# A hybrid attention and convolution layer: c as eight columns spread by TensorE, and a new order behind the first phase

**Trace summary.** The page is one execution under the profiler, slowest core; times in us unless marked ns, Lnnn a source line. Parts: engine busy times, 40 slices in busy tenths (PEclk is TensorE's granted clock), DMA queues, the critical chain, the costliest instruction groups (busy, mean ns, idle before and its releaser), DMA issues.

```text
span 401.7 us, 7240 instructions; the slowest of 8 cores (393.6 to 401.7 us)
## 1 busy us (share of the span) xinstructions
PE 355.2 (88%) x2818; PEld 318.0 (79%) x2818; DVE 251.1 (63%) x436; ACT 211.2 (53%) x361; POOL 91.4 (23%) x44
## 2 busy tenths in 40 slices
PE   0599996997989999999889999988999995999991
PEld 0499896986888778877668798887999885999881
DVE  2677775744653246484786446779841998567657
ACT  2364757756643444544564067777844753245521
POOL 0022124102922024224131022032322220003600
PEclk9999999799999999999999999988999998799997
DMA  7989999604789999995743493654792868155002
GB/s 182 332 271 293 325 315 343 246 2 158 286 248 331 307 314 270 266 324 153 235 160 108 147 308 114 210 209 158 205 277 100 318 152 291 47 171 203 2 0 104
DMA packets 23992, 85.20 MB, mean 212 GB/s; under 512 B 2276, under 2 KB 3092, under 8 KB 23832
## 3 DMA queue, kind: packets, MB, share of 16 engines
q1 hardware_dynamic: 23816, 84.69, 65.7%
q10 hardware_dynamic: 144, 0.06, 0.2%
HBM read 83.67 MB, written 1.08 MB: 211 GB/s over the span
## 4 chain that ended last, share of the span: by engine, by line
PE 51%; DMA 20%; DVE 14%; ACT 6%; issue 5%; SPq 2%; POOL 1%; DVEq 0%; ACTq 0%
PE acc L597 10%; PE acc L602 10%; PE acc L599 9%; DMA w_raw<-in_w_all 8%; DMA flow<-in_x_t 5%; PE score L700 3%; PE score L914 3%; DMA flow<-in_x 2%; PE outp L752 2%; DVE w_lo L461 2%; PE acc L649 2%; PE acc L868 2%; DMA lse_d<-k 2%; DVE k L1138 1%; PE outp L914 1%
## 5 line engine op out<-in xcount | busy, mean ns | idle before, releaser
L461 POOL TENSOR_TENSOR w_lo<-w_raw,w_hi 128x1024 fp32r<-128x1024 f32 x31 | 79.8, 2579 | 239.3 <-ACT w_hi L934 239.3
L934 ACT CAST w_hi<-w_raw 128x1024 fp32r<-128x1024 f32 x84 | 87.2, 1048 | 54.8 <-DMA w_raw<-in_w_all 30.5
L461 DVE TENSOR_TENSOR w_lo<-w_raw,w_hi 128x1024 fp32r<-128x1024 f32 x53 | 75.5, 1431 | 47.7 <-ACT w_hi L934 47.1
L597 PE MATMUL acc<-h_hi,w_hi 128*128 128x256 f32 (+2 forms) x432 | 67.6, 301 | 6.9 <-ACTq L1012 3.5
L597 PEld LDWEIGHTS acc<-h_hi,w_hi 128*128 128x128 f32 x432 | 57.9, 197 | 17.3 <-issue 11.2
L602 PE MATMUL acc<-h_hi,w_lo 128*128 128x256 f32 (+2 forms) x432 | 62.4, 287 | 1.2 <-DVE w_lo L461 1.0
L599 PE MATMUL acc<-h_lo,w_hi 128*128 128x256 f32 (+2 forms) x432 | 63.1, 290 | 0.0
L602 PEld LDWEIGHTS acc<-h_hi,w_lo 128*128 128x128 f32 x432 | 57.2, 194 | 1.6 <-DVE w_lo L461 1.2
L599 PEld LDWEIGHTS acc<-h_lo,w_hi 128*128 128x128 f32 x432 | 58.2, 197 | 0.0
L940 ACT ACTIVATE prob<-prob,neg_m 128x128 f32<-128x128 f32 (+2 forms) x24 | 10.9, 456 | 49.8 <-DVE neg_m L1212 49.8
L586 POOL CAST h_lo<-lr 128x384 fp32r<-128x384 f32 x8 | 11.1, 1387 | 50.8 <-DVE lr L1138 50.8
(11 more groups left out here) (194 smaller groups left out, 599.7 us busy)
## 6 DMA issues: line engine op xcount, KB each, us to landing
w_raw<-in_w_all SPq DMA_DIRECT2D x40, 1024.0 KB, 7.7
flow<-in_x_t SPq DMA_DIRECT2D x16, 512.0 KB, 6.7
flow<-in_x SPq DMA_DIRECT2D x16, 512.0 KB, 6.1
wide<-in_w_ada_t SPq DMA_DIRECT2D x12, 512.0 KB, 10.5
flow<-in_w_ada_t SPq DMA_DIRECT2D x12, 512.0 KB, 5.5
w_raw<-in_w_all SPq DMA_DIRECT2D x8, 512.0 KB, 8.7
xr<-in_xt_ext SPq DMA_DIRECT2D x8, 384.0 KB, 6.3
wide<-in_x_own SPq DMA_DIRECT2D x1, 1024.0 KB, 10.9
```

The lines of the kernel that those rows point to most:

```text
L461: tt_op(raw_tile(t, w_lo), raw_tile(t, w_raw), hi_tile(t).bitcast(F32), ALU.subtract).then_inc(done, 1)
L597: nc.tensor.matmul(to, w[0](k), x[0](k), start=(first and k == 0), stop=False, skip_group_check=True)
L934: nc.scalar.copy(hi_tile(t), raw_tile(t, w_raw)).then_inc(hi_done, 1)
```

**Timings so far.**

- time, median of 3 runs: 406.22 us (405.61 to 407.68)
- the profiled execution's own time: 403.5 us
- its span, slowest core (core 3): 401.7 us; cores 393.6 to 401.7 us
- TensorE busy: 355.2 us, 88%; granted clock 0.965 of full
- VectorE, ScalarE, GpSimd busy: 251.1, 211.2, 91.4 us
- read from memory: 83.67 MB

**Computes.**

```python
c_act = silu(c)                                     # c: (1, 1024)
shift, scale, gate = split(c_act @ w_ada + b_ada)   # 3 x 1024
h = x * (1 + scale) + shift                         # 2048 x 1024
q, k, v, z_attn, u_x, g_b, g_c, z_conv, g_mix_a, g_mix_b = split(h @ w_in + b_in)
# three groups of 4 heads: window/dilation 128/1, 512/4, 2048/16, linear bias, softmax; each gives o_g and lse_g
mix_w  = softmax(stack(lses), axis=groups)
y_attn = (sum_g(mix_w * o) * silu(z_attn)) @ w_proj_attn
y_conv = (g_b * conv3(g_c * u_x) * silu(z_conv)) @ w_proj_conv
merged = sigmoid(g_mix_a) * y_attn + sigmoid(g_mix_b) * y_conv
out    = LayerNorm(alpha * x + gate * (merged @ w_out + b_out))
```

**Modification.** c is no longer loaded as a row broadcast to 128 partitions. It comes as 8 more columns of `cols`, becomes silu(c) there, and eight TensorE products of a broadcast column with the identity spread it to all partitions in PSUM; VectorE and ScalarE copy half of it each to `c_row`. `cols` goes first in SyncE's queue, the identity is loaded by itself, and the first shift weights go ahead of x. Tile 0 is rounded by VectorE. Tiles `kt` are loaded ahead of the first projection's; seven rounded tiles in place of five, and the tiles behind the twelfth are rounded only when the first phase's results have been read. The pairs stand 1.5 fills apart in place of 2; the probabilities have four buffers in place of three; the log-sum-exp item stands at fill 36 in place of 43, the gate in an item of its own at 41, the mixing at fills 49 to 51 in place of 53 to 55, o3 at 28 in place of 26.

```diff
+PROB_ROOM = 4
-T_LAG, V_LAG = 3, 5
+T_LAG, V_LAG, V_LAG_PAIR, X_LAG = 3, 5, 4, 7
-WARM = 8
-LSE_AT = 43
-MIX_AT = [LSE_AT + 10 + g for g in range(3)]
+WARM_FIRST, WARM = 8, 12
+LSE_AT = 36
+GATE_AT = 41
+MIX_AT = [LSE_AT + 13 + g for g in range(3)]
-S_AT = {a: 4 + 2 * a if a in G3_TILES else 20 + (a - G1_TILES.start) for a in (*G3_TILES, *PAIRS)}
+S_AT = {a: 4 + 2 * a if a in G3_TILES else 20 + 3 * (a - G1_TILES.start) // 4 for a in (*G3_TILES, *PAIRS)}
...
         for a in S_AT:
+            if f == S_AT[a] + (V_LAG if a in G3_TILES else V_LAG_PAIR):
+                seq.append(Item("V", a, 0, []))
+        for a in S_AT:
             if f == S_AT[a] + T_LAG:
                 seq.append(Item("T", a, 0, []))
-        for a in S_AT:
-            if f == S_AT[a] + V_LAG:
-                seq.append(Item("V", a, 0, []))
         for a in G3_TILES:
-            if f == S_AT[a] + V_LAG + 1:
+            if f == S_AT[a] + X_LAG:
...
-        if f == 26:
+        if f == 28:
             seq.append(Item("o3", 0, 0, [nat(2 * ATT_T + 4), nat(2 * ATT_T + 5)]))
...
+        if f == GATE_AT:
+            seq.append(Item("gate", 0, 0, []))
...
+for _t in [("ks", k) for k in range(KT)] + [("kt", 0), ("kt", 1)]:
+    TILES.append(_t)
...
-HI = 5
+HI = 7
...
     SPLIT_AFTER.append(max(LAST_USE[SPLITS[_s - HI]], freed_at(SPLITS[_s] // 2), SPLIT_AFTER[-1]))
+    if _s >= KT + 4:
+        SPLIT_AFTER[-1] = max(SPLIT_AFTER[-1], FILL_POS[0] - 1)
...
-            prob = sb("prob", [P, 3, 2 * P], F32, same_place)
+            prob = sb("prob", [P, PROB_ROOM, 2 * P], F32, same_place)
...
-                jobs.append((POS["lse", 0, 0] + 1, 5, "gate", 0))
-                jobs.append((FILL_POS[LSE_AT + 7], 5, "groups' weights", 0))
+                jobs.append((POS["gate", 0, 0] + 1, 5, "gate", 0))
+                jobs.append((FILL_POS[LSE_AT + 8], 5, "groups' weights", 0))
...
-                sp.dma_start(c_row[:], c.broadcast_to([P, D])).then_inc(row_in, 16)
+                sp.dma_start(cols[:], cols_h).then_inc(cols_in, 16)
...
+                    if k == 0:
+                        sp.dma_start(ada_w[0][:, 1], w_ada_t[0, 1]).then_inc(ada_in[1][0], 16)
...
                 pe.wait_ge(zeroed, 1)
-                pe.wait_ge(summed, 1)
+                idle_products(WARM_FIRST)
+                pe.wait_ge(ident_in, 16)
+                pe.wait_ge(c_ready, 1)
+                for half in range(2):
+                    for j in range(KT // 2):
+                        k = half * KT // 2 + j
+                        mm = nc.tensor.matmul(outp[:, half, j * P:(j + 1) * P], c_act[:, k:k + 1].broadcast_to([P, P]), const(X_ID, P),
+                                              start=True, stop=True, skip_group_check=True)
+                    mm.then_inc(c_spread, 1)
                 idle_products(WARM)
+                pe.wait_ge(row_dve, 1)
+                pe.wait_ge(row_act, 1)
...
                     if it.kind == "lse":
                         pe.wait_ge(lse_ready, 1)
                         pe.wait_ge(pt_ready, NATT)
+                        mm = nc.tensor.transpose(turn[0:NATT, 0:P], lse[:], const(X_ID, P))
+                    if it.kind == "gate":
                         pe.wait_ge(summed, 3 * KT)
-                        nc.tensor.transpose(turn[0:NATT, 0:P], lse[:], const(X_ID, P))
+                        pe.wait_ge(lse_copied, 1)
                         mm = nc.tensor.transpose(turn[0:KT, P:2 * P], gate_c[:], const(X_ID, P))
...
-                act.dma_start(cols[:], cols_h).then_inc(cols_in, 16)
-                act.wait_ge(row_in, 16)
-                nc.scalar.activation(c_sig, c_row[:], ACT.Sigmoid).then_inc(row_sig, 1)
+                act.dma_start(const(X_ID, P), consts_h[:, X_ID:X_ID + P]).then_inc(ident_in, 16)
+                act.wait_ge(cols_in, 16)
+                nc.scalar.activation(c_sig[:], cols[:, C_C:C_C + KT], ACT.Sigmoid).then_inc(c_sig_done, 1)
+                act.wait_ge(c_spread, 2)
+                nc.scalar.copy(c_row[:, 512:D], outp[:, 1]).then_inc(row_act, 1)
...
                 for k in range(KT):
-                    round_w(k)
+                    if k:
+                        act.wait_ge(hi_done, 1)
+                        round_w(k)
...
-                    if n == FILL_POS[LSE_AT + 4]:
+                    if n == FILL_POS[LSE_AT + 6]:
                         act.wait_ge(gap_ready, 1)
...
+                dve.wait_ge(c_sig_done, 1)
+                tt_op(c_act[:], cols[:, C_C:C_C + KT], c_sig[:], ALU.mult).then_inc(c_ready, 1)
...
-                dve.wait_ge(row_sig, 1)
-                tt_op(c_row[:], c_row[:], c_sig, ALU.mult).then_inc(row_ready, 1)
-                dve.wait_ge(row_ready, 1)
+                dve.wait_ge(c_spread, 1)
+                nc.vector.tensor_copy(c_row[:, 0:512], outp[:, 0]).then_inc(row_dve, 1)
+                dve.wait_ge(row_dve, 1)
+                dve.wait_ge(row_act, 1)
...
                 shift_of(0)
+                wait_raw(dve, TILES[SPLITS[0]])
+                nc.vector.tensor_copy(hi_tile(TILES[SPLITS[0]]), raw_tile(TILES[SPLITS[0]], w_raw)).then_inc(hi_done, 1)
...
-                    if a >= 3:
-                        wait_item(dve, "T", a - 3, 0)
+                    if a >= PROB_ROOM:
+                        wait_item(dve, "T", a - PROB_ROOM, 0)
...
-                    if n == FILL_POS[LSE_AT + 3]:
+                    if n == FILL_POS[LSE_AT + 5]:
                         weigh_groups_1()
-                    if n == FILL_POS[LSE_AT + 5]:
+                    if n == FILL_POS[LSE_AT + 7]:
                         weigh_groups_2()
```

More of the change, by code:

```diff
@@ L69 @@
 C_CONV = C_ADA + 3 * KT
-NCOL = C_CONV + CONV_K * KT
+C_C = C_CONV + CONV_K * KT
+NCOL = C_C + KT
 X_ID = 0
@@ L171 @@
 TILES, LAST_USE, SPLIT = [], [], []
+for _t in [("ks", k) for k in range(KT)] + [("kt", 0), ("kt", 1)]:
+    TILES.append(_t)
+    LAST_USE.append(-1)
+    SPLIT.append(True)
 for _n, _it in enumerate(SEQ_PE):
@@ L196 @@
 NACC = 3
-PROJ = [n for n, it in enumerate(SEQ_PE) if n >= FILL_POS[0] and it.kind not in ("qt", "S", "T", "V", "lse", "out")]
+PROJ = [n for n, it in enumerate(SEQ_PE) if n >= FILL_POS[0] and it.kind not in ("qt", "S", "T", "V", "lse", "gate", "out")]
 BANK_OF = {n: u % NACC for u, n in enumerate(PROJ)}
@@ L257, in splits_after, with build @@
     return [s for s in range(len(SPLITS)) if SPLIT_AFTER[s] == pos]
-def build(nc, w_all, w_ada_t, c, xt_ext, x3_t, x3, x_own, cols_h, consts_h, b_out, ln_g, ln_b, out):
+def build(nc, w_all, w_ada_t, xt_ext, x3_t, x3, x_own, cols_h, consts_h, b_out, ln_g, ln_b, out):
     lse_d = nc.dram_tensor("lse_d", (NATT, P), F32).ap()
@@ L324, in build @@
         o_lo = sb("o_lo", [P, KA, OWN], F32R)
-        sb("rest_of_prob", [P, 2 * P])
+        sb("rest_of_prob", [P, 2 * 2 * P])
         q3_hi, q3_lo = o_hi, o_lo
@@ L333, in build @@
         c_row = sb("c_row", [P, D])
-        c_sig = v2[:].rearrange("p r c n -> p (r c n)")[:, 0:D]
+        c_sig = sb("c_sig", [P, KT])
+        c_act = sb("c_act", [P, KT])
         b_scale = sb("b_scale", [P, KT])
@@ L345, in build @@
         lse = sb("lse", [P, NATT])
-        lse_t, gate_t = k2[0:NATT, 0, 0, 0:P], k2[0:KT, 0, 1, 0:P]
+        lse_t, gate_t = k2[0:NATT, 0, 0, 0:P], c_row[0:KT, 0:P]
         lg = v1[0:HPG]
@@ L378, in build @@
         gw_in = [sem(f"gw_in{r}") for r in range(2)]
-        row_in, row_sig, row_ready = sem("row_in"), sem("row_sig"), sem("row_ready")
+        c_sig_done, c_ready, c_spread = sem("c_sig_done"), sem("c_ready"), sem("c_spread")
+        ident_in = sem("ident_in")
+        row_act, row_dve = sem("row_act"), sem("row_dve")
         summed = sem("summed")
@@ L518, in _ @@
                     sp.dma_start(xr[:, k % X_ROOM], xt_ext[k]).then_inc(x_in[k], 16)
-                    sp.dma_start(ada_w[k % ADA_ROOM][:, 1], w_ada_t[k, 1]).then_inc(ada_in[1][k % ADA_ROOM], 16)
+                    if k:
+                        sp.dma_start(ada_w[k % ADA_ROOM][:, 1], w_ada_t[k, 1]).then_inc(ada_in[1][k % ADA_ROOM], 16)
                     sp.dma_start(w_raw[:, k // 2, k % 2], w_all[k]).then_inc(ks_in[k], 16)
-                sp.dma_start(consts[:], consts_h).then_inc(consts_in, 16)
+                sp.dma_start(consts[:, P:NCONST], consts_h[:, P:NCONST]).then_inc(consts_in, 16)
                 for pair in range(PAIR0, PAIR0 + AHEAD):
@@ L737, in turns @@
                             first = sum(chunks[:c])
-                            mm = nc.tensor.transpose(turn[0:keys, room + c * P:room + (c + 1) * P], prob[:, a % 3, first:first + keys],
+                            mm = nc.tensor.transpose(turn[0:keys, room + c * P:room + (c + 1) * P], prob[:, a % PROB_ROOM, first:first + keys],
                                                      const(X_ID, P))
@@ L937, in soften @@
                     keys = {0: J3, 1: 2 * P, 2: K2}[a // 8]
-                    p = prob[:, a % 3, 0:keys]
+                    p = prob[:, a % PROB_ROOM, 0:keys]
```

(14 more changed lines are left out.)

**Outcome.** New time over old: 1.0148, so slower.

The changed kernel took 411.94 us (median of 4 runs, 408.44 to 412.91), the kernel before 405.92 us on the same footing (4 runs, 404.49 to 407.68). The ratio is 1.0148, with a 95% interval of 1.0102 to 1.0194: slower by 1.5%. The profiled execution took 412.91 us, its slowest core (core 3) a span of 411.1 us.

What follows compares the result with a forecast made beforehand. The prediction took TensorE, busy 88% of the span, to bound the kernel. From 406.2 us it took 2.3 (start) and 6.5 (merge) and added 1.5 (denser pairs): 398.9, predicted as 399 us, range 395 to 404.

Steps and rivals of the forecast that it cites:

- the denser pairs: At the pairs: 1.5 fills per pair makes VectorE and ScalarE late more often, eased by buffers and rounded tiles; 1.5 us more.
- The start: Up to TensorE's first product and behind it: less to transfer and tile 0 rounded on VectorE win 2.3 us.
- what tile 0 brings: At the first product: rounding tile 0 on VectorE takes off 1 to 2 us, most given back by transfers behind.
- the smaller load: In the transfer queue until 68 us: 0.52 MB less brings all that follows about 1.7 us forward.
- Behind the first phase: TensorE's 3.52 us wait for ScalarE after the first phase: nothing gained beyond the 1.7 us of the start.
- The merge: At the merge: mixing four fills earlier removes a 4.42 us wait and about 2.1 us of half clock; 6.5 us won.
- The way to slower that I named: All eight pairs wait 2 us on the turned probabilities, 12.8 us more, end 410 us; slower by over 0.5%: chance 0.05.

**Why the prediction was wrong.**

**The main cause of the outcome.** The kernel got slower because seven rounded tiles in place of five moved ScalarE's casts ahead in its fixed order, to where their weight tile was only being loaded. ScalarE stood 70.7 us at casts whose tile hadn't landed (30.5 before, core 3 in both), and what TensorE needed stood behind them in its list: a copy of 0.24 us came out at 125.16 us behind a cast that had waited 6.92 us, and TensorE had waited 4.32 us for it. With the casts put back to five places behind, and all else of the change kept, the seven buffers too, the kernel took 388.7 us beside 403.4 for the kernel before: 3.7% faster in place of 1.5% slower. With seven rounded tiles put into the kernel before and nothing else of the change, it took 420.7 us beside 403.4. The Trainium skill states that the queues of ScalarE, VectorE and GpSimd are "strict FIFO", first in, first out (PSUM — Partial Sum Buffer, "Engine vs sequencer instructions"). The trace agrees: that copy came out behind the waiting cast.

**The step that failed** was the one on the denser pairs. It counted the seven rounded tiles as an ease ("eased by the fourth buffer and seven rounded tiles: 1.5 us more"). I took the number for room and didn't ask what else it sets: it is also the place of each cast in the list, and the item that frees a raw buffer is the one that starts its load. The runs showed two things in its place. The early casts that came with the seven tiles cost about 5% here (0.9632 to 1.0148 of the kernel before), some 20 us. And the new order around the pairs cost nothing: with the casts back, the stretch from fill 20 to fill 41 (the fills are the projections in the list, numbered 0 to 56), which holds all the pairs, took 8.7 us less than before (against the kernel before, fill 20 ended 3.0 us earlier and fill 41 11.7). TensorE stood idle there for 2.0 us in place of 7.9 (medians of the cores). On core 2 the kernel before has waits of 1.2 and 3.5 us for the turned probabilities there, and of 1.8 and 1.4 us for accumulators; all four were gone. So the sign of that term was wrong too. Which of the spacing, the fourth buffer and the new order of the items gave it wasn't tried. Without the early casts the forecast would have missed on the other side: 0.963 of 405.9 us is 391 us, where 399 was forecast and 395 was the lower bound.

**The start, 2.3 us forecast to be won,** by 0.52 MB less in the transfer queue and tile 0 rounded on VectorE. The mechanism was right, the size too high. The first product came 4.7 us earlier on core 3 and the end of the first step 2.4 us on the median core, but the first phase ended only 0.9 us earlier (1.5 with the casts back). From 18 to 68 us the transfers were 99% busy at 316 GB/s, where they had been 96% and 310. Behind its first product TensorE waited 4.4 us in all for the x of a next step (7.1 less the first wait of 2.7), where it had waited 0.7 (3.7 less 2.95). The forecast let the transfers give back most of what tile 0 brings, and kept the whole 1.7 us of the smaller load.

**Behind the first phase, nothing forecast** beyond that. TensorE's wait for ScalarE ahead of the first fill went from 3.52 to 3.20 us: right. What I left out is that the convolution's first tiles are now rounded in time: 3.3 us won from the end of fill 3 to that of fill 4. Seven rounded tiles in the kernel before gave the same 3.3 us, so this is theirs.

**The merge, 6.5 us forecast to be won,** by mixing the heads four fills earlier. The merge itself gave 6.5 us on the median core (12.8 us behind at the last fill, 6.3 behind the first four products of the merge, `pa`), with no wait ahead of it and 0.40 us a group from the first product on. What the step put at nothing is the price of the earlier place. ScalarE now waits for the mixed heads among the fills, 3.04 us on core 3 with the casts put back, and the way from fill 54 to fill 55 takes 4.5 us in place of 2.9. So 1.6 of the 6.5 us were lost again ahead of the merge.

**The way to slower that I named** was the turned probabilities coming late at all eight pairs, because VectorE and ScalarE had too much to do. The kernel did wait for them, but first at 121 us, long ahead of the first pair, and by the order of the list.

**What stays open.** With the casts five places behind, the stretch from fill 9 to fill 20 still lost 3.3 us against before (-6.3 to -3.0), with waits of 1.2 and 0.9 us for accumulators that ScalarE frees (core 2). The list of the far group's items changed there as well, and no run took it apart. The part of the new order that won the 8.7 us between fills 20 and 41 is open too.

**What to carry to other kernels.**

A count of buffers that also sets the place of work in a static order is two changes in one: take the room, and choose the place by itself. Before work moves ahead in an engine's fixed list, ask for each piece when its data lands there, not when its output has room. If the item that frees its input buffer is the one just in front, the engine waits out the load, and everything behind stands with it. The same question belongs to the end of a chain that moves ahead (here the mixed heads): the wait at its old place could be priced from the timeline, 6.5 us, and the wait at its new place was forgotten.

**What the runs showed of the hardware.**

Half clock adds to some of these waits. Up to the end of the last product the median core ran at half clock for 20.5 us in the kernel before, 25.6 in the changed one, 35.8 with only the seven rounded tiles put into the kernel before, and 10.2 in the changed one with the casts five places behind. One such place: on core 3 of the changed kernel the clock was at half from 126 to 129 us, behind the wait of 4.32 us, and the eight weighing products took 3.22 us where they took 1.94 at full clock.
